# Norm tiles issued four at a time, and the GLA preparation split into a shared part and two head pairs

## The chip, the cores and the metric

The kernel runs on all 8 cores of one Trainium2 chip. Each core works on its own part of the batch (one prompt, sixteen decode samples) with no exchange between cores. The metric is the time of one execution on the device in microseconds, that of the slowest core.

## The reference

One step of a hybrid decoder layer. `x` is a prompt of 16 meta tokens and 2048 tokens per core, plus 16 single-token samples, all of width 1024:

```python
h = rmsnorm(x, norm_mix)                       # x * rsqrt(mean(x*x) + eps) * w
(qa, ka, va, za, ba, aa, qb, kb, vb, rb, lrb, gate_a, gate_b) = split(h @ w_in)
# branch A: causal conv, silu, gated delta rule with 4 heads (chunked)
# branch B: gated linear attention (GLA), 4 heads, key 128, value 256
lg = log_sigmoid(lrb @ w_gk2 + b_gk) / 16      # log decay per token and key channel
Bc = cumsum(lg)                                # within a chunk
attn = causal(q * exp(Bc)) @ (k * exp(-Bc)).T
o = (q * exp(Bc)) @ S + attn @ v
S = S * exp(Bc_last) + (k * exp(Bc_last - Bc)).T @ v
# a sample instead does one recurrent step: S = S*exp(lg) + k v^T ; o = q S
x = x + (sig(gate_a)*(o_a' @ w_a_out) + sig(gate_b)*(o_b' @ w_b_out)) @ w_o
h = rmsnorm(x, norm_ffn)
x = x + (gelu(causal_dwconv3(h @ w_up)) * (h @ w_gate)) @ w_down
y = rmsnorm(x, norm_final)
```

The new recurrent states and convolution tails are outputs as well.

## The kernel before

**Tiling.** The 2080 columns of a core (16 meta tokens, 2048 prompt tokens, 16 samples) are 18 token tiles: tile 0 has 16 rows, tiles 1 to 16 have 128, tile 17 holds the 16 samples. The kernel runs stage after stage, with a barrier of all engines between stages: norm of x (`norm_tiles`, first call), convolution and projections of branch A, the delta rule, projections of branch B, GLA, output gates, mixing, output projection with the residual, the second norm (`norm_tiles`, second call), the feed-forward part with the last norm in its last job.

**Order and waits.** Every instruction goes through a helper (`ACT`, `COPY`, `TT`, `STT`, `MM`, `TR`, `DMA`), so the profile shows helper lines: L223 is an activation, L227 and L228 a copy on ScalarE and VectorE, L231 `TT`, L239 `STT`, L242 a matmul, L245 a transpose by TensorE. Engines issue in program order. A wait is put in wherever a tracked object was last written by another engine or, off TensorE, by the same one. A PSUM bank is one tracked object (`PT[bank]`), and every access to it, a read too, is booked as a write: two engines that use different columns of one bank still take turns in program order. `DMA` puts transfers in turn on the SP and the ScalarE queue; a transfer issued from ScalarE stands in that engine's instruction order.

**`norm_tiles`.** For each of the 18 tiles: `get_x` (in the first call a DMA of 512 KB into one of two buffers `xst`; in the second call the rows are on chip), a Square with row sum on ScalarE into the scratch `jk`, a small Copy, Ln and Exp that give 1/rms in `nst`, an `STT` on VectorE that writes the scaled rows to `hb` (two buffers), eight transposes on TensorE into bank `bank0 + ti % 2`, and one copy of the bank to `hT` or `h2T`, on VectorE for even tiles and on ScalarE for odd ones. Program order is tile after tile.

**GLA.** `interleave` takes several generators and advances each to its next `yield` in turn, in rounds, until all are finished; so it writes the program order. For tile `ti` it interleaves three:

- `gla_rec(ti)`: round 0, twelve matmuls (`khat`·v into bank 6 or 7, `qt`·S and `atm`·v into bank 2+h); round 1, state update `gS` on VectorE; 2, `gSbf` copies on ScalarE; 3, four Squares `ojk` with row sum and a copy to `gsc`; 4, Ln and Exp on `gsc`; 5, `gon` on VectorE; 6, eight transposes; 7, copies to `obT`.
- `gla_prep(ti + 1)`, 13 rounds: 0, the gate matmul (`wgk`,`lrbT`, f32, bank 0); 1, Exp to `ltok`; 2, Ln on `ltok`; 3, suffix-sum matmul (`ltok`,`c_trisuf`, bank 0) and four transposes of k into bank 1; 4, Exp to `eE`; 5, `khat` on VectorE (reads bank 1) and the prefix-sum matmuls (`c_tris`,`ltok`, one per head, bank 2+h); 6 to 9, the three Exps `eB`, `eNB`, `gcol` of one head each; 10, `gqt` and `gkt`; 11, the attention matmul of each head (bank 2+h); 12, the masked `gatm`.
- `dec_gla(ti - 1)`, one sample, 12 rounds: for each of 4 heads, first the DMA of its state `Sg` (128 KB, on the ScalarE queue), the matmul of the row of v (`vtok`,`sel_b`, bank 1) and its scaled copy `gtmp` on ScalarE; then `Sgn` on VectorE; then two f32 matmuls (`decqb`,`Sgn`, bank 1), the copy `odecb` on ScalarE and the DMA of the new state out.

Before the loop, `gla_prep(0)` runs alone. The loop has 17 iterations; the first has no `dec_gla`, the last no `gla_prep`.

Of the kernel before, what the change touches and what calls it, by code (L numbers as in the profile page):

```python
# [7 lines left out]
F32 = mybir.dt.float32  # L8
# [4 lines left out]
D = 1024  # L13
# [181 lines left out]
def build(stage=99, dbg=None):  # L195
# [16 lines left out]
    with st:  # L212
# [9 lines left out]
        def ACT(out, in_, func, reads=(), writes=(), **kw):  # L222
            return em.op("act", lambda e: e.activation(out=out, in_=in_, func=func, **kw), reads, writes)  # L223
# [14 lines left out]
        def STT(out, in0, scalar, in1, op0, op1, reads=(), writes=()):  # L238
            return em.op("dve", lambda e: e.scalar_tensor_tensor(out=out, in0=in0, scalar=scalar, in1=in1, op0=op0, op1=op1), reads, writes)  # L239
# [4 lines left out]
        def TR(out, in_, ident, reads=(), writes=()):  # L244
            return em.op("pe", lambda e: e.transpose(out, in_, ident), reads, writes)  # L245
# [62 lines left out]
        def tile_src(ti):  # L308
# [3 lines left out]
                return I["xs"][0:16, :]  # L312
            return I["xp"][128 * (ti - 1):128 * ti, :]

        def norm_tiles(dstT, dstTT, get_x, nwt, Tnwt, bank0):
            mk = sb.mark()
            hb = [sb("hb%d" % i, [128, D], BF16) for i in range(2)]
            Thb = [T("hb%d" % i) for i in range(2)]
            jk = sb("jk", [128, D], BF16)
            Tjk = T("jk")  # L320
            st_ = sb("nst", [128, 18, 4], F32)
            Tst_l = [T("nst%d" % i) for i in range(18)]
            for ti in range(18):
                c0, n = TILES[ti]
                xa, xr = get_x(ti)
                Tst = Tst_l[ti]
                s = ti % 2
                ACT(jk[0:n, :], xa, AF.Square, xr, [Tjk, Tst], accum_out=st_[0:n, ti, 0:1])
                ACT(st_[0:n, ti, 3:4], eps_col[0:n, 0:1], AF.Copy, [], [Tst])
                ACT(st_[0:n, ti, 1:2], st_[0:n, ti, 0:1], AF.Ln, [], [Tst], scale=1.0 / D, bias=eps_col[0:n, 0:1])  # L330
                ACT(st_[0:n, ti, 2:3], st_[0:n, ti, 1:2], AF.Exp, [], [Tst], scale=-0.5)
                STT(hb[s][0:n, :], xa, st_[0:n, ti, 2:3], nwt[0:n, :], ALU.mult, ALU.mult, xr + [Tst, Tnwt], [Thb[s]])
                bk = bank0 + s
                for kc in range(8):
                    TR(pbf(bk)[:, kc * 128:kc * 128 + n], hb[s][0:n, kc * 128:(kc + 1) * 128], ident_b[0:n, 0:n], [Thb[s]], [PT[bk]])
# [6 lines left out]
        nw_bc = sb("nw_bc", [128, D], F32)  # L342
        Tnw = T("nw")
        DMA(nw_bc[:, :], I["norm_mix"][0:1, :].partition_broadcast(128), writes=[Tnw], own=Tnw)
        xst = [sb("xst%d" % i, [128, D], F32) for i in range(2)]
        Txst = [T("xst%d" % i) for i in range(2)]

        def get_x0(ti):
            c0, n = TILES[ti]
            s = ti % 2  # L350
            DMA(xst[s][0:n, :], tile_src(ti), writes=[Txst[s]], own=Txst[s])
            return xst[s][0:n, :], [Txst[s]]

# [625 lines left out]
        COPY("dve", sel_b[:, :], sel_f[:, :], [], [Tsel])  # L979
        em.barrier()  # L980
        sb.release(mk)
        ltok = sb("ltok", [128, 512], F32)
        Tlt = T("ltok")
        eE = sb("eE", [128, 512], F32)
        TeE = T("eE")
        khat_l = [sb("khat%d" % i, [128, 512], BF16) for i in range(2)]
        Tkh_l = [T("khat%d" % i) for i in range(2)]
        gsc = sb("gsc", [128, 16], F32)
        Tgsc = T("gsc")
        ojk2 = sb("ojk2", [128, 256], BF16)  # L990
# [27 lines left out]
        odecb = sb("odecb", [128, 8, 16], F32)  # L1018
        Todecb = T("odecb")

        def gla_prep(ti):
            c0, n = TILES[ti]
            cs = slice(c0, c0 + n)
            pb_ = ti % 2
            khat, Tkh = khat_l[pb_], Tkh_l[pb_]
            H = range(4)
            MM(PB[0][0:n, 0:512], lrbT[0:17, cs], wgk[0:17, :], True, True, [Tlrb, Twgk], [PT[0]])
            yield
            ACT(ltok[0:n, :], PB[0][0:n, 0:512], AF.Exp, [], [PT[0], Tlt], scale=-1.0)
            yield  # L1030
            ACT(ltok[0:n, :], ltok[0:n, :], AF.Ln, [], [Tlt], bias=eps_col[0:n, 2:3])
            yield
            MM(PB[0][0:n, 0:512], cn["c_trisuf"][0:n, 0:n], ltok[0:n, :], True, True, [Tlt], [PT[0]])
            for h in H:
                TR(pbf(1)[0:n, h * 128:(h + 1) * 128], obT[:, 4 + h, cs], ident_b[:, :], [Tqk[ti]], [PT[1]])
            yield
            ACT(eE[0:n, :], PB[0][0:n, 0:512], AF.Exp, [], [PT[0], TeE])
            yield
            TT("dve", khat[0:n, :], pbf(1)[0:n, 0:512], eE[0:n, :], ALU.mult, [TeE], [PT[1], Tkh])
            for h in H:  # L1040
                MM(PB[2 + h][:, 0:n], ltok[0:n, h * 128:(h + 1) * 128], cn["c_tris"][0:n, 0:n], True, True, [Tlt], [PT[2 + h]])
            yield
            for h in H:
                d_, TD, bk = gh[h], gh[h]["T"], 2 + h
                ACT(d_["eB"][:, 0:n], PB[bk][:, 0:n], AF.Exp, [], [PT[bk], TD["eB"]], bias=eps_col[:, 1:2])
                ACT(d_["eNB"][:, 0:n], PB[bk][:, 0:n], AF.Exp, [], [PT[bk], TD["eNB"]], scale=-1.0)
                ACT(d_["hb"][pb_]["col"][:, 0:1], PB[bk][:, n - 1:n], AF.Exp, [], [PT[bk], d_["hT"][pb_]["col"]])
                yield
            for h in H:
                d_, TD = gh[h], gh[h]["T"]  # L1050
                TT("dve", d_["hb"][pb_]["qt"][:, 0:n], obT[:, h, cs], d_["eB"][:, 0:n], ALU.mult, [Tqk[ti], TD["eB"]], [d_["hT"][pb_]["qt"]])
                TT("dve", d_["kt"][:, 0:n], obT[:, 4 + h, cs], d_["eNB"][:, 0:n], ALU.mult, [Tqk[ti], TD["eNB"]], [TD["kt"]])
            yield
            for h in H:
                d_, TD, bk = gh[h], gh[h]["T"], 2 + h
                MM(PB[bk][0:n, 128:128 + n], d_["kt"][:, 0:n], d_["hb"][pb_]["qt"][:, 0:n], True, True, [TD["kt"], d_["hT"][pb_]["qt"]], [PT[bk]])
            yield
            for h in H:
                d_, TD, bk = gh[h], gh[h]["T"], 2 + h
                TT("dve", d_["hb"][pb_]["atm"][0:n, 0:n], PB[bk][0:n, 128:128 + n], cn["c_m01"][0:n, 0:n], ALU.mult, [], [PT[bk], d_["hT"][pb_]["atm"]])  # L1060
            yield

        def gla_rec(ti):
            c0, n = TILES[ti]
            cs = slice(c0, c0 + n)
            pb_ = ti % 2
            khat, Tkh = khat_l[pb_], Tkh_l[pb_]
            H = range(4)
            for h in H:
                d_, TD, bk = gh[h], gh[h]["T"], 2 + h  # L1070
# [417 lines left out]
```

How the kernel before makes its waits and increments, by code:

```python
    def _wait(self, E, deps):  # L49
        kn = self.known[E]
        best = {}
        for d in deps:
            if d is None:
                continue
            key, sem, val = d
            if E == "pe" and key == "pe":
                continue
            if kn.get(key, 0) >= val:
                continue
            if key not in best or best[key][2] < val:
                best[key] = d
        for key, (k2, sem, val) in best.items():
            self.eng[E].wait_ge(sem, val)
            kn[key] = val
# [10 lines left out]
    def op(self, E, fn, reads=(), writes=()):  # L75
        self._wait(E, self._deps(reads, writes))
        inst = fn(self.eng[E])
        self.cnt[E] += 1
        inst.then_inc(self.sem[E], 1)
        tok = (E, self.sem[E], self.cnt[E])
        for t in reads:
            t.r[E] = tok
        for t in writes:
            t.w = tok
            t.r = {}
        self.nops += 1
        return inst
# [9 lines left out]
    def dma(self, Q, out, in_, reads=(), writes=(), own=None):  # L97
        self._wait(Q, self._deps(reads, writes))
        ds = self._dsem(own)
        inst = self.eng[Q].dma_start(out=out, in_=in_)
        ds[1] += 16
        inst.then_inc(ds[0], 16)
        tok = (ds[2], ds[0], ds[1])
        for t in reads:
            t.r[ds[2]] = tok
        for t in writes:
            t.w = tok
            t.r = {}
        self.nops += 1
        return inst
```

## Time and profile before

| | us |
|---|---|
| median of the 2 runs shown | 3084.81 (3013.82 and 3155.81) |
| profiled execution, its own time | 3006.69 |
| its span, slowest core | 3005.1 |
| spans of the 8 cores | 2985.1 to 3005.1 |

| Engine | busy us | share of the span |
|---|---|---|
| TensorE matmul | 1981.6 | 66% |
| TensorE weight load | 1109.1 | 37% |
| VectorE | 1186.1 | 39% |
| ScalarE | 1035.4 | 34% |
| GpSimd | 123.0 | 4% |

The page of the profile divides the span into slices and shows, by line and tile, how long each group of instructions was busy and what the engine waited for before it. Busy shares are means over very different stages, so the stage that a change touches has to be read by itself: its busy times and granted TensorE clock in a window, and its instructions in order of time. Of the two runs shown, the lower one is 7 us above the profiled execution.

### The profile page before, as it was taken

The numbers are of one execution on the slowest core, as the hardware profiler recorded it, in microseconds if no ns is written. First come the engines' busy times: TensorE is split into PE (matmuls) and PEld (weight loads), VectorE is DVE, ScalarE is ACT, GpSimd is POOL, SyncE is SP. The second block draws the span as 40 slices with busy tenths as digits, with TensorE's granted clock in tenths as the row PEclk, the third lists the DMA queues.
The fourth block names the chain that finished last, engine by engine and source line by source line (L and its number), as shares of the span: only waits on it lengthen the run. The fifth ranks groups of instructions, "written<-read, shape, count | busy, mean of one in ns | idle before, by whom it ended". The sixth has DMA issues, their size and how long they took to land.

```text
span 3005.1 us, 36769 instructions; the slowest of 8 cores (2985.1 to 3005.1 us)
## 1 busy us (share of the span) xinstructions
PE 1981.6 (66%) x9816; PEld 1109.1 (37%) x9816; DVE 1186.1 (39%) x2896; ACT 1035.4 (34%) x3222; POOL 123.0 (4%) x185
## 2 busy tenths in 40 slices
PE   1267546666666666976555558599462789898963
PEld 0133224434444443533333334255232444344420
DVE  1247744445444442223333322122132455555553
ACT  2358444444544443224444423122023212121123
POOL 0010100000000000000000000022000100000000
PEclk9999755555555555975555569799785899999985
DMA  2230000000000003101111130500401322121211
GB/s 68 70 43 1 1 10 8 15 8 15 15 8 15 15 8 47 22 3 38 41 41 41 41 74 8 91 1 1 142 8 15 46 32 32 25 39 25 29 50 74
DMA packets 92418, 94.97 MB, mean 32 GB/s; under 512 B 7390, under 2 KB 80862, under 8 KB 92118
## 3 DMA queue, kind: packets, MB, share of 16 engines
q0 software_dynamic: 45808, 37.28, 8.7%
q10 hardware_dynamic: 23294, 27.64, 3.0%
q1 hardware_dynamic: 23118, 27.71, 2.9%
q8 instruction: 88, 1.44, 0.2%
q14 instruction: 110, 0.90, 0.1%
HBM read 107.36 MB, written 22.52 MB: 43 GB/s over the span
## 4 chain that ended last, share of the span: by engine, by line
PE 52%; ACT 15%; DVE 13%; DMA 9%; issue 9%; ACTq 1%; DVEq 1%; POOL 0%; SPq 0%; POOLq 0%
PE pb L242 50%; DVE cv L239 3%; PE pb L245 3%; DMA Sg<-sg 2%; DVE cvf L239 2%; DMA wgb<-w_in 1%; DMA wo<-w_o 1%; DVE hb L239 1%; ACT jk L223 1%; DMA xst<-xp 1%; DMA wsl<-w_in 1%; ACT ojk L223 1%; ACT A L227 1%; ACT gu L223 1%; ACT cvf L223 1%
## 5 line engine op out<-in xcount | busy, mean ns | idle before, releaser
L242 PE MATMUL pb<-h2T,wsl 128*128 128x416 bf16 x1760 | 333.9, 354 | 74.2 <-DVE aT L231 59.5
L242 PE MATMUL pb<-hT,wsl 128*128 128x416 bf16 (+1 forms) x1320 | 249.8, 352 | 58.6 <-DMA wsl<-w_in 38.2
L242 PEld LDWEIGHTS pb<-h2T,wsl 128*128 128x128 bf16 x1760 | 177.2, 101 | 229.2 <-issue 103.9
L242 PE MATMUL pb<-wsl,aT 128*128 128x512 bf16 (+1 forms) x792 | 191.4, 403 | 34.3 <-DVE x L231 30.6
L242 PEld LDWEIGHTS pb<-hT,wsl 128*128 128x128 bf16 (+1 forms) x1320 | 131.9, 101 | 175.8 <-issue 81.6
L231 DVE TENSOR_TENSOR x<-x,pb 128x512 f32<-128x512 f32 (+1 forms) x180 | 123.5, 686 | 163.8 <-PE pb L242 163.8
L227 ACT ACTIVATE preF<-pb 128x416 f32<-128x416 f32 x110 | 57.1, 520 | 316.7 <-PE pb L242 316.7
L245 PE MATMUL pb<-ident_b,hb 128*128 128x128 bf16 (+1 forms) x288 | 33.8, 291 | 153.8 <-DVE hb L239 153.8
L242 PE MATMUL pb<-decqb,Sgn 128*128 128x1 f32 x256 | 60.0, 338 | 111.7 <-ACT gSbf L227 25.3
L242 PEld LDWEIGHTS pb<-wsl,aT 128*128 128x128 bf16 (+1 forms) x792 | 77.0, 100 | 149.2 <-issue 68.5
L231 DVE TENSOR_TENSOR sg<-pb,sg 128x416 f32<-128x416 f32 x80 | 47.4, 592 | 195.8 <-ACT sg L223 106.2
L242 PE MATMUL pb<-B,A 128*128 128x128 bf16 (+1 forms) x264 | 65.5, 292 | 85.0 <-ACT ojk L223 78.2
L242 PEld LDWEIGHTS pb<-decqb,Sgn 128*128 128x128 f32 x256 | 57.4, 312 | 133.3 <-issue 133.3
L239 DVE SCALAR_TENSOR_TENSOR cvf<-preF,wcfT,cvf 128x2064 f32<-128x2064 f32 x44 | 104.2, 2369 | 4.6
L223 ACT ACTIVATE sg<-pb 128x416 f32<-128x416 f32 x80 | 41.4, 518 | 171.4 <-PE pb L242 171.4
L239 DVE SCALAR_TENSOR_TENSOR Sgn<-Sg,gdec,gtmp 128x256 f32<-128x256 f32 x64 | 31.0, 484 | 171.9 <-DMA Sg<-sg 80.6
L231 DVE TENSOR_TENSOR aT<-gu,pb 128x416 bf16<-128x416 bf16 x110 | 64.6, 588 | 81.8 <-PE pb L242 51.6
L239 DVE SCALAR_TENSOR_TENSOR derr<-pb,dbc,dvb 128x1 f32<-128x1 f32 x64 | 13.9, 217 | 209.9 <-PE pb L242 209.9
L242 PE MATMUL pb<-A,B 128*128 128x128 bf16 (+1 forms) x332 | 79.8, 275 | 22.2 <-DVE P L231 19.6
L242 PE MATMUL pb<-wo,mixT 128*128 128x512 bf16 (+1 forms) x288 | 65.1, 390 | 41.4 <-DMA wo<-w_o 41.4
L231 DVE TENSOR_TENSOR P<-pb,P 128x128 bf16<-128x128 f32 (+1 forms) x332 | 74.2, 280 | 40.7 <-PE pb L242 40.3
L223 ACT ACTIVATE gu<-cvf 128x2080 bf16<-128x2080 f32 x22 | 42.6, 1938 | 136.7 <-DVE cvf L239 136.7
(365 smaller groups left out, 3738.8 us busy)
## 6 DMA issues: line engine op xcount, KB each, us to landing
wsl<-w_ffn_in POOLq DMA_DIRECT2D x22, 512.0 KB, 6.0
wsl<-w_in POOLq DMA_DIRECT2D x10, 1024.0 KB, 13.7
Sg<-sg ACTq DMA_DIRECT2D x64, 128.0 KB, 2.0
ng_s<-Sgn SPq DMA_DIRECT2D x64, 128.0 KB, 1.7
wsl<-w_ffn_out POOLq DMA_DIRECT2D x6, 768.0 KB, 7.0
xst<-xp ACTq DMA_DIRECT2D x8, 512.0 KB, 3.7
xst<-xp SPq DMA_DIRECT2D x8, 512.0 KB, 4.6
Sd<-sd SPq DMA_DIRECT2D x16, 256.0 KB, 2.9
```

The source lines that it names most:

```text
L223: return em.op("act", lambda e: e.activation(out=out, in_=in_, func=func, **kw), reads, writes)
L227: return em.op("act", lambda e: e.activation(out=out, in_=in_, func=AF.Copy), reads, writes)
L231: return em.op(E, lambda e: e.tensor_tensor(out=out, in0=in0, in1=in1, op=op), reads, writes)
L239: return em.op("dve", lambda e: e.scalar_tensor_tensor(out=out, in0=in0, scalar=scalar, in1=in1, op0=op0, op1=op1), reads, writes)
L242: return em.op("pe", lambda e: e.matmul(out, lhsT=lhsT, rhs=rhs, start=start, stop=stop), reads, writes)
L245: return em.op("pe", lambda e: e.transpose(out, in_, ident), reads, writes)
```

## The change

Three edits.

1. `norm_tiles` becomes a generator per tile, run by a new `run_window` with four generators at a time. `run_window` fills up to four, advances each by one step per round, and fills again only when some have finished; as all four start together they finish together, so the program order is by batches of four tiles: four `get_x`, four Squares with their Copies, four Lns, four Exps, four `STT`, four sets of eight transposes, four copies. `hb` has four buffers, and the banks are `bank0` to `bank0 + 3`. In the first call `xst` has four buffers.
2. `gla_prep` is split into `gla_shared` (gate matmul, `ltok`, suffix sum, k transposes, `eE`, `khat`; 6 rounds) and `gla_heads` (prefix-sum matmuls, Exps, `gqt`/`gkt`, attention matmul, `gatm`; 5 rounds, the three Exps of both heads in one). `ltok` has two buffers, `khat` three.
3. The loop of tile `ti` interleaves `gla_rec(ti)`, `gla_heads(ti + 1)` for heads 0 and 1, the same for heads 2 and 3, `gla_shared(ti + 2)`, `dec_gla(ti - 1)`. Before the loop stand `gla_shared(0)`, `gla_shared(1)` and both `gla_heads(0)`.

```diff
+        def run_window(make_gen, items, width):
+            items = list(items)
+            active = []
+            nxt = 0
+            while active or nxt < len(items):
+                while len(active) < width and nxt < len(items):
+                    active.append(make_gen(items[nxt]))
+                    nxt += 1
+                keep = []
+                for g in active:
+                    try:
+                        next(g)
+                        keep.append(g)
+                    except StopIteration:
+                        pass
+                active = keep
...
-            hb = [sb("hb%d" % i, [128, D], BF16) for i in range(2)]
+            NB = 4
+            hb = [sb("hb%d" % i, [128, D], BF16) for i in range(NB)]
...
-            for ti in range(18):
+            def gen(ti):
                 c0, n = TILES[ti]
                 xa, xr = get_x(ti)
                 Tst = Tst_l[ti]
-                s = ti % 2
+                s = ti % NB
+                yield
                 ACT(jk[0:n, :], xa, AF.Square, xr, [Tjk, Tst], accum_out=st_[0:n, ti, 0:1])
                 ACT(st_[0:n, ti, 3:4], eps_col[0:n, 0:1], AF.Copy, [], [Tst])
+                yield
                 ACT(... AF.Ln ...)
+                yield
                 ACT(... AF.Exp ...)
+                yield
                 STT(hb[s][0:n, :], xa, st_[0:n, ti, 2:3], nwt[0:n, :], ...)
+                yield
                 bk = bank0 + s
                 for kc in range(8):
                     TR(pbf(bk)[:, kc * 128:kc * 128 + n], hb[s][...], ...)
+                yield
                 COPY("act" if ti % 2 else "dve", dstT[:, :, c0:c0 + n], ...)
+                yield
+            run_window(gen, range(18), NB)
...
-        xst = [sb("xst%d" % i, [128, D], F32) for i in range(2)]
+        xst = [sb("xst%d" % i, [128, D], F32) for i in range(4)]
...
-            s = ti % 2
+            s = ti % 4
...
-        ltok = sb("ltok", [128, 512], F32)
+        ltok_l = [sb("ltok%d" % i, [128, 512], F32) for i in range(2)]
-        khat_l = [sb("khat%d" % i, [128, 512], BF16) for i in range(2)]
+        khat_l = [sb("khat%d" % i, [128, 512], BF16) for i in range(3)]
...
-        def gla_prep(ti):
+        def gla_shared(ti):
+            MM(PB[0][0:n, 0:512], lrbT[0:17, cs], wgk[0:17, :], ...)
+            yield
+            ACT(ltok[0:n, :], PB[0][0:n, 0:512], AF.Exp, ...)
+            yield
+            ACT(ltok[0:n, :], ltok[0:n, :], AF.Ln, ...)
+            yield
+            MM(PB[0][0:n, 0:512], cn["c_trisuf"][0:n, 0:n], ltok[0:n, :], ...)
+            for h in range(4):
+                TR(pbf(1)[0:n, h * 128:(h + 1) * 128], obT[:, 4 + h, cs], ...)
+            yield
+            ACT(eE[0:n, :], PB[0][0:n, 0:512], AF.Exp, ...)
+            yield
+            TT("dve", khat[0:n, :], pbf(1)[0:n, 0:512], eE[0:n, :], ...)
+            yield
+
+        def gla_heads(ti, heads):
+            H = heads
             for h in H:
                 MM(PB[2 + h][:, 0:n], ltok[...], cn["c_tris"][0:n, 0:n], ...)
             yield
             for h in H:
                 ACT(d_["eB"] ...); ACT(d_["eNB"] ...); ACT(... "col" ...)
-                yield
+            yield
             for h in H:
                 TT("dve", ... "qt" ...); TT("dve", ... "kt" ...)
             yield
...
-        interleave([gla_prep(0)])
+        interleave([gla_shared(0)])
+        interleave([gla_shared(1)])
+        interleave([gla_heads(0, (0, 1)), gla_heads(0, (2, 3))])
         for ti in range(17):
-            interleave([gla_rec(ti), gla_prep(ti + 1) if ti + 1 < 17 else None, dec_gla(ti - 1) if ti >= 1 else None])
+            interleave([gla_rec(ti),
+                        gla_heads(ti + 1, (0, 1)) if ti + 1 < 17 else None,
+                        gla_heads(ti + 1, (2, 3)) if ti + 1 < 17 else None,
+                        gla_shared(ti + 2) if ti + 2 < 17 else None,
+                        dec_gla(ti - 1) if ti >= 1 else None])
```

## Rows read from the trace of the kernel before

**Rows 1.** Windows: us, busy and count of PE, PEld, DVE, ACT, POOL; clock; DMA

```profile
34.00:134.00 100.00, 16.54 (x136) 12.67 (x136) 27.67 (x27) 40.70 (x98) 0.00 (x0) 1.00 0.30 87
1355.00:1773.00 418.00, 236.79 (x944) 155.67 (x942) 143.33 (x425) 175.19 (x627) 0.15 (x1) 0.52 0.13 42
2221.00:2302.00 81.00, 16.90 (x144) 12.96 (x144) 28.11 (x27) 41.02 (x100) 0.00 (x0) 0.52 0.02 7
```

**Rows 2.** Timeline, first norm: start, us, engine, line, op, tiles [idle before <-releaser]

```profile
68.84 1.05 ACT L223 ACTIVATE jk<-xst 128x1024 bf16<-128x1024 f32 x1
...
70.08 0.20 ACT L223 ACTIVATE nst<-eps_col 128x1 f32<-128x1 f32 x1
...
71.14 1.28 DVE L239 SCALAR_TENSOR_TENSOR hb<-xst,nst,nw_bc 128x1024 bf16<-128x1024 f32 x1 [4.58 <-ACT nst L223]
...
72.57 1.01 PE L245 MATMUL pb<-ident_b,hb 128*128 128x128 bf16 x8 [4.74 <-DVE hb L239]
73.69 0.69 DVE L228 COPY hT<-pb 128x1024 bf16<-128x1024 bf16 x1 [1.26 <-PE pb L245]
```

**Rows 3.** Timeline, second norm: an Exp and the Square that follows it

```profile
2233.01 0.20 ACT L223 ACTIVATE nst<-nst 128x1 f32<-128x1 f32 x1
2233.12 1.04 ACT L223 ACTIVATE jk<-x 128x1024 bf16<-128x1024 f32 x1
```

**Rows 4.** Transfers from 30 to 140 us: GB/s in 40 slices; issues

```profile
GB/s 7 207 66 226 89 0 30 243 112 0 0 210 171 0 0 195 186 0 0 110 238 36 6 34 225 122 0 6 207 168 0 0 186 194 4 0 24 0 0 107
...
xst<-xp ACTq DMA_DIRECT2D x8, 512.0 KB, 3.7
```

**Rows 5.** Timeline, GLA: first recurrence matmul of iteration 1 and of iteration 15

```profile
1351.64 0.42 PE L242 MATMUL pb<-vtok,khat 128*128 128x256 bf16 x1
...
1717.35 0.37 PE L242 MATMUL pb<-vtok,khat 128*128 128x256 bf16 x1
```

**Rows 6.** Timeline, GLA: iteration 7 from its first weight load to the next

```profile
1508.70 0.29 PEld L242 LDWEIGHTS pb<-vtok,khat 128*128 128x128 bf16 x1
...
1511.56 2.07 PE L242 MATMUL pb<-wgk,lrbT 17*128 17x512 f32 x2
...
1514.05 0.47 ACT L223 ACTIVATE gtmp<-pb,decqb 128x256 f32<-128x256 f32 x1 [4.73 <-PE pb L242]
...
1516.99 2.05 PE L242 MATMUL pb<-ltok,c_trisuf 128*128 128x512 f32 x2 [0.57 <-ACT odecb L227]
...
1519.07 0.20 ACT L223 ACTIVATE gsc<-eps_col 128x1 f32<-128x1 f32 x1
...
1519.94 0.48 ACT L223 ACTIVATE gtmp<-pb,decqb 128x256 f32<-128x256 f32 x1 [0.66 <-PE pb L242]
...
1521.77 1.66 DVE L239 SCALAR_TENSOR_TENSOR gon<-pb,gsc,onB_bc 128x256 bf16<-128x256 f32 x4
...
1522.40 2.04 PE L242 MATMUL pb<-c_tris,ltok 128*128 128x128 f32 x8 [2.61 <-DVE gon L239]
1523.34 0.68 DVE L231 TENSOR_TENSOR khat<-pb,eE 128x512 bf16<-128x512 bf16 x1
...
1525.25 0.17 ACT L227 ACTIVATE odecb<-pb 128x2 f32<-128x2 f32 x1 [3.87 <-PE pb L242]
...
1531.56 0.33 ACTq L100 DMA_DIRECT2D Sg<-sg  x1
...
1533.91 0.48 DVE L239 SCALAR_TENSOR_TENSOR Sgn<-Sg,gdec,gtmp 128x256 f32<-128x256 f32 x1 [2.12 <-DMA Sg<-sg]
...
1535.28 0.29 PEld L242 LDWEIGHTS pb<-vtok,khat 128*128 128x128 bf16 x1
```

**Rows 7.** Timeline, GLA: first Exps of two heads that follow each other

```profile
1348.42 0.36 ACT L223 ACTIVATE eB<-pb,eps_col 128x128 f32<-128x128 f32 x1
...
1349.31 0.36 ACT L223 ACTIVATE eB<-pb,eps_col 128x128 f32<-128x128 f32 x1
```

**Rows 8.** Timeline, GLA: the gate matmul pair of iteration 13

```profile
1668.14 1.12 PE L242 MATMUL pb<-wgk,lrbT 17*128 17x512 f32 x2
```

More of the change, by code:

```diff
@@ L313, in tile_src @@
             return I["xp"][128 * (ti - 1):128 * ti, :]
+        def run_window(make_gen, items, width):
[14 more added lines that the diff above has]
+                active = keep
         def norm_tiles(dstT, dstTT, get_x, nwt, Tnwt, bank0):
+            NB = 4
             mk = sb.mark()
-            hb = [sb("hb%d" % i, [128, D], BF16) for i in range(2)]
-            Thb = [T("hb%d" % i) for i in range(2)]
+            hb = [sb("hb%d" % i, [128, D], BF16) for i in range(NB)]
+            Thb = [T("hb%d" % i) for i in range(NB)]
             jk = sb("jk", [128, D], BF16)
@@ L344, in build @@
         DMA(nw_bc[:, :], I["norm_mix"][0:1, :].partition_broadcast(128), writes=[Tnw], own=Tnw)
-        xst = [sb("xst%d" % i, [128, D], F32) for i in range(2)]
-        Txst = [T("xst%d" % i) for i in range(2)]
+        xst = [sb("xst%d" % i, [128, D], F32) for i in range(4)]
+        Txst = [T("xst%d" % i) for i in range(4)]
         def get_x0(ti):
             c0, n = TILES[ti]
-            s = ti % 2
+            s = ti % 4
             DMA(xst[s][0:n, :], tile_src(ti), writes=[Txst[s]], own=Txst[s])
@@ L981, in build @@
         sb.release(mk)
-        ltok = sb("ltok", [128, 512], F32)
-        Tlt = T("ltok")
+        ltok_l = [sb("ltok%d" % i, [128, 512], F32) for i in range(2)]
+        Tlt_l = [T("ltok%d" % i) for i in range(2)]
         eE = sb("eE", [128, 512], F32)
         TeE = T("eE")
-        khat_l = [sb("khat%d" % i, [128, 512], BF16) for i in range(2)]
-        Tkh_l = [T("khat%d" % i) for i in range(2)]
+        khat_l = [sb("khat%d" % i, [128, 512], BF16) for i in range(3)]
+        Tkh_l = [T("khat%d" % i) for i in range(3)]
         gsc = sb("gsc", [128, 16], F32)
@@ L1019, in build @@
         Todecb = T("odecb")
-        def gla_prep(ti):
+        def gla_shared(ti):
             c0, n = TILES[ti]
             cs = slice(c0, c0 + n)
-            pb_ = ti % 2
-            khat, Tkh = khat_l[pb_], Tkh_l[pb_]
-            H = range(4)
+            khat, Tkh = khat_l[ti % 3], Tkh_l[ti % 3]
+            ltok, Tlt = ltok_l[ti % 2], Tlt_l[ti % 2]
             MM(PB[0][0:n, 0:512], lrbT[0:17, cs], wgk[0:17, :], True, True, [Tlrb, Twgk], [PT[0]])
@@ L1033, in gla_prep @@
             MM(PB[0][0:n, 0:512], cn["c_trisuf"][0:n, 0:n], ltok[0:n, :], True, True, [Tlt], [PT[0]])
-            for h in H:
+            for h in range(4):
                 TR(pbf(1)[0:n, h * 128:(h + 1) * 128], obT[:, 4 + h, cs], ident_b[:, :], [Tqk[ti]], [PT[1]])
@@ L1039, in gla_prep @@
             TT("dve", khat[0:n, :], pbf(1)[0:n, 0:512], eE[0:n, :], ALU.mult, [TeE], [PT[1], Tkh])
+            yield
+        def gla_heads(ti, heads):
+            c0, n = TILES[ti]
+            cs = slice(c0, c0 + n)
+            pb_ = ti % 2
+            ltok, Tlt = ltok_l[ti % 2], Tlt_l[ti % 2]
+            H = heads
             for h in H:
@@ L1066, in gla_rec @@
             pb_ = ti % 2
-            khat, Tkh = khat_l[pb_], Tkh_l[pb_]
+            khat, Tkh = khat_l[ti % 3], Tkh_l[ti % 3]
             H = range(4)
```

## Prediction

> **What bounds the kernel now.** I read the busy shares first, then windows over the stages that the diff touches, then those stages in order of time. No engine bounds any of the three. In both norms and in GLA the reader is to see that even the busiest engine idles for most or much of the window: ScalarE has 41 of 100 us in the first norm and 41 of 81 in the second, TensorE 237 of 418 in GLA [rows 1]. What sets the time there is the chain of one instruction waiting for another in program order, so the question for each edit is what the new program order puts behind what. The mean granted clock of 0.52 in GLA says that TensorE mostly runs at the lower of its two levels, 1.2 GHz [rows 1].
>
> **Norms: before.** A tile is a serial chain: Square at 68.84, VectorE's `hb` at 71.14 (2.3 later), transposes at 72.57 (1.43 later), the copy out at 73.69 (1.12 later) [rows 2]. An odd tile's copy stands ahead of the next Square on ScalarE, an even tile's does not. 18 tiles take 100 us in the first norm (about 5.7 each, with exposed transfers) and 81 in the second (4.5 each) [rows 1].
>
> **Norms: after.** In a batch of four, Square and Copy of one tile occupy ScalarE for 1.24 us up to the Copy's start [rows 2], and an activation that waits for nothing starts 0.11 after a short one before it [rows 3]: 1.35 per tile, 5.4 for four. Four Lns and Exps, also free of each other, add 1.2, by the same 0.1 to 0.2 spacing. Then VectorE needs four `hb` of 1.28, some 1.2 apart: three more steps, 3.6. From the last `hb` to its transposes and copy it is 1.43 + 1.12, and the copy on ScalarE holds the next batch's Squares for 0.9. Sum 5.4 + 1.2 + 3.6 + 2.55 + 0.95 = 13.7 per batch, 3.4 per tile. The even tiles' copies hide behind the last transposes. Second norm: three batches at 13.7, the first at 15 (a table load of 1.3, there before too), the last two tiles 7: 63 against 80.5, **gain 17.5**. VectorE's 28 us of work stay below that.
>
> First norm: of four transfers two go by ScalarE's queue, and there they stand behind the odd tiles' copies of the batch before. They are issued some 13.7 into the batch (0.35 each), and a transfer takes 3.7 to land [rows 4]; the second Square of the batch waits for it about 1.7. So 13.7 + 0.7 + 1.7 = 16.1, I take 16.3 per batch. The first batch now starts four transfers of 512 KB at once (three of x and the weight row). The best slice of that stretch moves 243 GB/s [rows 4], 2.15 us per transfer; the last lands near 42 instead of 38, so the batch takes 17.4. Sum 17.4 + 3 x 16.3 + 7.2 = 73.5 against 102: **gain 28**, bounds 25 and 31. The Trainium skill ("DMA: Bandwidth & Descriptors", sections Specifications and Issuing engines are not separate DMA queues) says that transfers of all issuing engines interleave on the same 16 DMA engines, and gives an HBM limit of about 358 GB/s for a core; this trace shows at most 243. By the page's rate the four would land 3 us sooner and the gain would be 31.
>
> **GLA: one iteration before.** From its first recurrence weight load (t = 0) to the next it takes 26.58; the mean over iterations 1 to 15 is 365.7 / 14 = 26.1 [rows 5, 6]. Seen from t = 0: gate matmul 2.86, `gtmp` of the first sample head 5.35, end of the Squares (`gsc`) 10.37, second `gtmp` 11.24, `gon` 13.07, `khat` 14.64, `odecb` 16.55, last state transfer issued 22.86, its `Sgn` 25.21, next iteration 26.58 [rows 6]. Head Exps (0.89 per head [rows 7]) lie in the tail, beside the waits for state transfers, 2.35 from issue to `Sgn` [rows 6]. That is cheap cover.
>
> **GLA: one iteration after.** Round 0 puts the eight prefix-sum matmuls (2.04 [rows 6]) before the gate matmul: gate at 4.9, `gtmp` at 2.86 + 2.04 + 2.49 = 7.4. `gtmp` is ahead of the head Exps on ScalarE, so these can't use the idle time before it; all twelve now follow it, 4 x 0.89 = 3.56. Behind them stand `ltok`, `gSbf` and the four Squares, 5.02 as before from `gtmp` to `gsc` [rows 6]: 7.4 + 3.56 + 5.02 = 16.0. The attention matmuls of round 3 use banks 2 to 5, which the Squares of the same round touch just before; TensorE waits for the last Square, and the suffix-sum matmul is queued behind: it starts at 16.3 instead of 8.3. It costs 2.95 to the second `gtmp` [rows 6]: 19.25. The next state transfer, issued at 16.0, is hidden. `gon` follows `gtmp` by 1.83 before, where VectorE was held by a late state; I take 1.1 (between bare Ln and Exp, 0.8, and 1.83): 20.35. `khat` 1.57 later [rows 6], 21.9. Here the split gains nothing: the sample's matmuls write bank 1, which `khat` reads, so they still wait for it, and `odecb` comes 1.91 after it [rows 6], 23.8. Then two heads are left, each a transfer of 0.07 + 2.35 and from `Sgn` 1.37 to the end of its matmuls and 0.45 more to `odecb`: `Sgn` at 26.2, `odecb` 28.0, `Sgn` 30.45, next iteration 31.8. The prefix sums and Exps that left the tail (2.0 and 3.6) leave bare transfer waits behind; before, they hid there.
>
> The dense stretch of TensorE at the iteration's start grows from 4.7 to 7 us. At the low level the gate pair takes 2.07 [rows 6]; in 4 of 14 iterations it took 1.12 to 1.46, as in [rows 8], because the clock had risen to its full level (2.4 GHz) during the stretch. With two us more matmul work ahead of its end this will happen more often. Bounds: nothing gained (0), or prefix sums and gate both at half their time, (2.04 + 2.07) / 2, plus the shorter v-row matmul, less the 0.25 that the mean before has already: 2.4 at most with the low-level iteration as the base. I take 1.1, half way. So 31.8 - 1.1 = 30.7 against 26.1: **4.6 more, 14 times, +64**; bounds 14 x 3.3 = +46 and 14 x 5.7 = +80.
>
> Around it: `gla_shared(1)` runs alone ahead of the loop with nothing beside it, 2.07 + 2.05 for its matmuls [rows 6] and some 2.4 for Exp, Ln and transposes, +6.5; iteration 0, without samples, I make 1.7 shorter; iteration 15 has no shared part and comes out even; iteration 16 is as before. The third `khat` and second `ltok` buffer cost nothing: they are memory, with no wait that any row shows. GLA in all **+69** (bounds +51 and +85).
>
> **Sum.** Against the profiled execution's own 3006.7: -28 - 17.5 + 69 = +23, **3030 us**. The median shown, 3084.8, is that of two runs 142 apart; the lower, 3013.8, is near the profiled execution and is what I compare with.
>
> **Rivals.**
>
> A. The head work does leave the path, as the two-tile look-ahead would allow: TensorE fills the idle time it has (181 of 418 us [rows 1]) and an iteration stays at 26.1. For it: `ltok` is a whole iteration early. Against it: the Exps are behind `gtmp` in program order. Time 3006.7 - 45.5 + 5 = 2966, within 2%. Chance 0.08.
>
> B. GLA gets truly shorter, because what the split takes from between `gon` and the sample's matmuls (2.04 [rows 6]) comes off each iteration and more Exps overlap: 3.1 off, 23.0 per iteration, 14 x 3.1 = 43: 2923, faster. It decides from 1.4 off per iteration (2946). Against: `khat` and bank 1. Chance 0.04.
>
> C. The norm batches do not overlap. If four tiles in lockstep hold the engines as long as four in turn (each Square waiting for the Copy and statistics of the tile before it), both norms keep their 5.7 and 4.5 per tile, and the 45.5 us are not there: 3006.7 + 69 = 3076, slower by 2.3%. It decides once the norms give less than 9 us. For it: all of these go through one `jk` and one engine. Against: [rows 3], where a Square starts before the Exp ahead of it is done. Chance 0.08.
>
> **How the numbers follow.** The forecast has 0.80. Its own range: GLA bounds and norm bounds together give 3009 to 3050; with the 7 us between the profiled execution and the other undisturbed run, 3000 to 3057. That leaves out A, B and C, 0.20 in all, so it is also the range. About 2% is what a measurement of this kernel can tell from no change: limits 2946 and 3067. Faster is B, 0.04; slower is C, 0.08; the rest, 0.88, is no measurable change: two real effects of opposite sign.
>
> **What would show it.** Norm windows of about 74 and 63 us; between batches of the first a wait for `xst`. In GLA, iterations of 30 to 32 us; the suffix-sum matmul at 16 from the iteration's start, after the last `ojk`; twelve head Exps in one run behind `gtmp`; `Sgn` matmuls released by `khat`; more gate pairs near 1.1. I am wrong if iterations are at 26 or less (A, B), if norm windows stay near 100 and 81 (C), or if the twelve Exps start before the first `gtmp`.

## The result, and the profile after

The changed kernel takes 3034.6 us in the median of 43 runs, the kernel before 3011.6 in 42; the ratio is 1.007, 95% interval 1.0054 to 1.0086. So the change costs 0.7%, and with this many runs that is clear of zero. Some executions of either kernel are disturbed and take up to several per cent longer; the ratios and intervals here and below leave them out. The profiled execution of the changed kernel has a span of 3031.9 us against 3005.1 (its slowest core is core 1, before it was core 7; the spans of the cores of one kernel lie up to 22 us apart). Over all eight cores the mean span grew by 26 us, from 2995.9 to 3021.8.

The table gives three stages of those two cores, in us from the start of the span. A norm is taken from its first Square to the first transfer of the next stage, which waits for the barrier.

| | before | after | difference |
|---|---|---|---|
| first norm | 34.2 to 136.6 | 34.7 to 113.0 | -24.1 |
| GLA, gate matmul of tile 0 to the next stage's first weight transfer | 1323.0 to 1772.9 | 1297.7 to 1817.0 | +69.5 |
| second norm | 2221.8 to 2302.5 | 2263.7 to 2326.7 | -17.7 |
| sum | | | +27.7 |

The three stages that were edited account for the 26.8 us between the spans, to within 1 us. The first norm differs between cores: taken core by core it became 23 to 29 us shorter, 26.8 in the mean. The second became 17.6 to 17.7 us shorter on each. The page of the changed kernel, its first lines with the span and the busy shares:

```profile
span 3031.9 us, 36766 instructions; the slowest of 8 cores (3010.2 to 3031.9 us)
## 1 busy us (share of the span) xinstructions
PE 1974.6 (65%) x9816; PEld 1107.2 (37%) x9816; DVE 1192.4 (39%) x2896; ACT 1025.1 (34%) x3222; POOL 120.9 (4%) x185
```

Matmul, VectorE and ScalarE instruction counts are those of before, and the busy times agree to within 1%. The same work is done; only waiting has moved.

Windows over the first norm (without its last 3 us), iterations 1 to 14 of GLA, and the second norm, in the columns of [rows 1]:

```profile
34.00:110.00 76.00, 15.53 (x128) 11.90 (x128) 24.79 (x25) 36.58 (x98) 0.00 (x0) 1.00 0.38 119
1332.00:1762.00 430.00, 207.38 (x840) 136.64 (x839) 136.88 (x378) 156.17 (x560) 0.00 (x0) 0.54 0.11 34
2263.00:2328.00 65.00, 16.90 (x144) 12.96 (x144) 26.99 (x27) 37.42 (x100) 0.00 (x0) 0.52 0.04 12
```

ScalarE now works 37 of 65 us of the second norm, against 41 of 81 before; in iterations 1 to 14 of GLA TensorE works 207 of 430. In the kernel before it worked 212 of 365 in the same fourteen iterations (window 1352:1717; the window of [rows 1] is longer, up to the end of the stage). The norms became denser and GLA thinner.

The timeline of GLA in the changed kernel, one iteration from its first weight load at 1484.78 to the next, with the instructions that answer to [rows 6]:

```profile
1484.78 0.29 PEld L242 LDWEIGHTS pb<-vtok,khat 128*128 128x128 bf16 x1
...
1487.50 1.91 PE L242 MATMUL pb<-c_tris,ltok 128*128 128x128 f32 x8
1489.35 2.07 PE L242 MATMUL pb<-wgk,lrbT 17*128 17x512 f32 x2
...
1491.84 0.47 ACT L223 ACTIVATE gtmp<-pb,decqb 128x256 f32<-128x256 f32 x1 [6.39 <-PE pb L242]
1492.21 0.36 ACT L223 ACTIVATE eB<-pb,eps_col 128x128 f32<-128x128 f32 x1
...
1495.70 0.17 ACT L223 ACTIVATE gcol3b<-pb 128x1 f32<-128x1 f32 x1
...
1500.41 0.20 ACT L223 ACTIVATE gsc<-eps_col 128x1 f32<-128x1 f32 x1
1500.46 0.27 PE L242 MATMUL pb<-gqt3b,gkt 128*128 128x128 bf16 x1 [0.30 <-ACT ojk L223]
...
1500.52 2.02 PE L242 MATMUL pb<-ltok,c_trisuf 128*128 128x512 f32 x2
...
1504.57 1.66 DVE L239 SCALAR_TENSOR_TENSOR gon<-pb,gsc,onB_bc 128x256 bf16<-128x256 f32 x4
1506.14 0.68 DVE L231 TENSOR_TENSOR khat<-pb,eE 128x512 bf16<-128x512 bf16 x1
1506.97 0.99 PE L242 MATMUL pb<-decqb,Sgn 128*128 128x1 f32 x4 [3.68 <-DVE khat L231]
...
1514.65 0.48 DVE L239 SCALAR_TENSOR_TENSOR Sgn<-Sg,gdec,gtmp 128x256 f32<-128x256 f32 x1 [3.77 <-DMA Sg<-sg]
...
1516.02 0.29 PEld L242 LDWEIGHTS pb<-vtok,khat 128*128 128x128 bf16 x1
```

Three readings. `gtmp` waits 6.39 us for TensorE, which has the recurrence matmuls, the prefix sums and the gate pair ahead of it, and all head Exps run from 1492.21 to 1495.87, behind it. The last attention matmul waits for the last Square (`ojk`), and the suffix-sum matmul follows it at 15.7 us into the iteration, where it was at 8.3 [rows 6]. The matmuls of the second sample head wait for `khat` (3.68 us). Iterations 1 to 14 take 30.74 us on average (1331.89 to 1762.18), against 26.1 [rows 5]; the eight cores have means of 30.67 to 30.74, and of 25.9 to 26.1 before.

### The profile page after: what moved, and what is told of

The parts are those of the page before. It is cut to its first block, busy times and chain, and to the rows that moved or that the text cites. A ratio compares the mean times of both kernels' runs of the same rounds, so it can differ in the third digit from the quotient of the medians.

```text
span 3031.9 us, 36766 instructions; the slowest of 8 cores (3010.2 to 3031.9 us)
## 1 busy us (share of the span) xinstructions
PE 1974.6 (65%) x9816; PEld 1107.2 (37%) x9816; DVE 1192.4 (39%) x2896; ACT 1025.1 (34%) x3222; POOL 120.9 (4%) x185
## 4 chain that ended last, share of the span: by engine, by line
PE 53%; ACT 16%; DVE 14%; issue 9%; DMA 8%; ACTq 1%; DVEq 1%; POOL 0%; SPq 0%; POOLq 0%
PE pb L242 50%; PE pb L245 3%; DVE cv L239 3%; DVE cvf L239 2%; DMA wgb<-w_in 1%; DMA Sg<-sg 1%; ACT ojk L223 1%; DMA wo<-w_o 1%; ACT jk L223 1%; DMA xst<-xp 1%; DMA wsl<-w_in 1%; DVE hb L239 1%; ACT A L227 1%; ACT gu L223 1%; ACT cvf L223 1%
## 5 line engine op out<-in xcount | busy, mean ns | idle before, releaser
L242 PEld LDWEIGHTS pb<-h2T,wsl 128*128 128x128 bf16 x1760 | 177.4, 101 | 233.9 <-issue 109.0
L242 PE MATMUL pb<-decqb,Sgn 128*128 128x1 f32 x256 | 58.5, 332 | 156.1 <-DVE khat L231 51.6
L223 ACT ACTIVATE gu<-cvf 128x2080 bf16<-128x2080 f32 x22 | 42.6, 1937 | 136.6 <-DVE cvf L239 136.6
```

Of the source, the lines that this page charges most:

```text
L242: return em.op("pe", lambda e: e.matmul(out, lhsT=lhsT, rhs=rhs, start=start, stop=stop), reads, writes)
```

## The experiments

Each kernel ran in alternation with the kernel before. "Iterations" are always iterations 1 to 14 of GLA on the profiled core, read as the mean distance between the first recurrence matmuls. In the six of these kernels where all eight cores were read (`khat` later, sample first, states ahead, undivided with the sample first, heads late, Exps in one clump) the means of the cores lie within 0.4 us of each other, so these figures are firmer than the times of a few runs.

### The norm edit alone

The kernel before with edit 1 of the change (`run_window`, `norm_tiles`, four `xst`) and nothing of edits 2 and 3.

> The kernel before with the norm edit alone (batches of four, four xst and hb buffers); GLA as before. My theory: the two norm windows give back 28 and 17.5 us, so the time is 45 us below the kernel before (ratio 0.985), and GLA iterations stay at 26.1 us. Rival, the batches cost or gain something elsewhere too (another phase of the TensorE clock in the stages that follow): a ratio over 0.99 or under 0.98 with the same windows.

Ratio 0.9857 (0.976 to 0.996), fastest runs 2962.2 against 3007.4: 45 us less. The first norm ends at 109.0 (28 less than before from its first Square), the second takes 62.9. The mean GLA iteration is 26.0. Both terms are as forecast. From the end of the first norm to the first Square of the second it takes 2088.8 us, against 2085.2 before, and 702.7 against 702.6 after the second norm, so no gain or loss above 4 us came with it elsewhere. The interval of the ratio is wide: one of the four runs compared took 3003.3, the other three 2962.2 to 2965.0.

### The GLA split alone

The kernel before with edits 2 and 3, `norm_tiles` and `xst` as before.

> The kernel before with the GLA split alone; norms as before. My theory: iterations of 30.7 us against 26.1 (14 times), 6.5 us of the shared part of tile 1 alone before the loop, 69 us in all (ratio 1.023). Rival, that part of the loss comes with the norm edit (later stages) and GLA by itself costs less: under 55 us.

The two runs compared, of four, took 3077.7 and 3081.2, most of those of the kernel before 3007 to 3010: 70 us more. Iterations 30.76 on average. With the run before, the two edits add: -45 and +70 make +25, and +23 was measured.

### `khat` one round later

```diff
             ACT(eE[0:n, :], PB[0][0:n, 0:512], AF.Exp, [], [PT[0], TeE])
             yield
+            yield
             TT("dve", khat[0:n, :], pbf(1)[0:n, 0:512], eE[0:n, :], ALU.mult, [TeE], [PT[1], Tkh])
```

> The changed kernel with one empty round before khat, so khat stands in round 6, behind the matmuls of the second sample head in program order. My theory: those matmuls no longer wait for khat through bank 1 and start 2 us sooner, as do the transfers behind them; iterations of 28.8 instead of 30.7 us, 27 us less in all than the changed kernel (ratio to the kernel before 0.998). Rival, the wait for khat is only where the delay is seen and the row of gon, transposes and obT copies sets the time anyway: under 8 us less (ratio 1.005).

Four of the five runs compared took 2997.2 to 3000.5, the fifth 3030.3; ratio 0.9954 (0.989 to 1.002). Iterations take 28.43 on average, 2.3 less than the changed kernel. The waits of the sample's matmuls for `khat` add up to 4.1 us in these fourteen iterations, against 51.6 in the changed kernel. So the wait through bank 1 was real and on the path: half of the 4.6 us that an iteration had lost came back by moving one VectorE instruction behind the sample's matmuls.

### The sample first in each round

```diff
-            interleave([gla_rec(ti),
+            interleave([dec_gla(ti - 1) if ti >= 1 else None,
+                        gla_rec(ti),
                         gla_heads(ti + 1, (0, 1)) ..., gla_heads(ti + 1, (2, 3)) ...,
-                        gla_shared(ti + 2) if ti + 2 < 17 else None,
-                        dec_gla(ti - 1) if ti >= 1 else None])
+                        gla_shared(ti + 2) if ti + 2 < 17 else None])
```

> The changed kernel with the sample's generator first in each round instead of last; the same instructions. My theory, that the loss is one of program order (gtmp behind the gate matmul with the twelve head Exps behind gtmp, the second state transfer behind the Squares): gtmp starts 0.6 us into the iteration, the head Exps as soon as the prefix sums are there, the transfers sooner; I work out iterations of 24.5 to 25.5 us, 75 to 85 us less than the changed kernel (ratio 0.98 to 0.983). Rival, that the loss is the wait of the attention matmuls for the Squares, which stays in this order: iterations of 29 us or more, ratio over 0.997.

Fastest runs 2936.8 and 2938.0, ratio 0.9737 (0.962 to 0.985), some 95 us below the changed kernel with the same instructions. Iterations take 24.35 on average. Both are slightly better than the range that I had worked out. The timeline of this kernel, one iteration from its first recurrence matmul at 1428.70:

```profile
1428.97 0.47 ACT L223 ACTIVATE gtmp<-pb,decqb 128x256 f32<-128x256 f32 x1 [0.72 <-PE pb L242]
...
1431.96 0.37 ACT L223 ACTIVATE eB<-pb,eps_col 128x128 f32<-128x128 f32 x1 [2.52 <-PE pb L242]
...
1433.08 2.07 PE L242 MATMUL pb<-wgk,lrbT 17*128 17x512 f32 x2
...
1436.69 0.33 ACTq L100 DMA_DIRECT2D Sg<-sg  x1
...
1440.84 2.02 PE L242 MATMUL pb<-ltok,c_trisuf 128*128 128x512 f32 x2
...
1453.02 0.39 PE L242 MATMUL pb<-vtok,khat 128*128 128x256 bf16 x1
```

`gtmp` is out 0.3 us into the iteration, so the head Exps start at 3.3, once the first prefix sums are there, and run beside the gate pair, and the second state is asked for before the Squares. The suffix sum still waits behind the Squares (12.1), which the rival named as the loss. That wait alone can't have been it, since the rival asked for iterations of 29 us or more. The run moves several things at once; what each is worth it doesn't tell.

### State transfers ahead

```diff
-        Sg = [sb("Sg%d" % i, [128, 256], F32) for i in range(2)]
+        Sg = [sb("Sg%d" % i, [128, 256], F32) for i in range(4)]
...
         def dec_gla(b):
+            for h in range(4):
+                DMA(Sg[h][:, :], I["sg"][b, h], writes=[TSg[h]], own=TSg[h], q="act")
             for h in range(4):
-                DMA(Sg[s][:, :], I["sg"][b, h], writes=[TSg[s]], own=TSg[s])
```

> The changed kernel with four state buffers Sg, and all four state transfers of a sample issued in its first round. My theory, that the transfers of the last two heads lie bare at the end of each iteration of the changed kernel: in its trace Sgn of the fourth head starts 1.6 us after gtmp where 0.65 is bare, Sgn of the third 1.1; so 1.2 to 1.5 us less per iteration, 18 to 24 us in all (ratio to the kernel before near 1.000). Rival, that the four transfers (0.33 us each on the ScalarE queue, together in front of the first gtmp) only move the wait: under 8 us less than the changed kernel (ratio 1.005).

Ratio 1.0008 (0.997 to 1.005), iterations 29.17 on average, 1.57 less than the changed kernel; fastest run 3004.3. That is what was expected, at its upper end. In this kernel's timeline the fourth head's `Sgn` follows its `gtmp` at once, and the third's still waits for VectorE's place behind an `obT` copy:

```profile
1440.88 0.47 ACT L223 ACTIVATE gtmp<-pb,decqb 128x256 f32<-128x256 f32 x1 [1.08 <-PE pb L242]
1441.94 0.48 DVE L239 SCALAR_TENSOR_TENSOR Sgn<-Sg,gdec,gtmp 128x256 f32<-128x256 f32 x1
...
1444.60 0.47 ACT L223 ACTIVATE gtmp<-pb,decqb 128x256 f32<-128x256 f32 x1 [0.67 <-PE pb L242]
1445.24 0.48 DVE L239 SCALAR_TENSOR_TENSOR Sgn<-Sg,gdec,gtmp 128x256 f32<-128x256 f32 x1 [2.82 <-ACT gtmp L223]
```

### Undivided preparation, sample first

The norm edit, `gla_prep` as before, and

```diff
-            interleave([gla_rec(ti), gla_prep(ti + 1) if ti + 1 < 17 else None, dec_gla(ti - 1) if ti >= 1 else None])
+            interleave([dec_gla(ti - 1) if ti >= 1 else None, gla_rec(ti), gla_prep(ti + 1) if ti + 1 < 17 else None])
```

> The norm edit, the GLA preparation undivided as in the kernel before, and the sample's generator first in each round. It asks if the division is worth anything once the order is mended. My theory, that the gain of the sample-first order comes from gtmp and the transfers standing ahead and not from the division: the head Exps go back beside the transfer waits, iterations of 23 to 24.5 us, time within 12 us of the divided kernel in that order, about 2930 (ratio 0.973 to 0.977). Rival, that the division is what lets the sample-first order work: iterations of 25.5 us or more, ratio over 0.98.

Ratio 0.979 (0.969 to 0.988), from two runs only, 2929.5 and the profiled one at 2962.1, so the time is weakly measured. The trace is clear: iterations of 23.86 us on average (23.8 to 24.0 on the eight cores), 0.5 less than with the divided preparation in the same order (24.2 to 24.4). The division is not what made the sample-first order fast.

### Norm tiles evenly spaced

```diff
             while active or nxt < len(items):
-                while len(active) < width and nxt < len(items):
+                rnd += 1
+                if rnd % 2 and len(active) < width and nxt < len(items):
...
                 s = ti % NB
                 yield
+                for _ in range(pre):     # 4 in the first norm, 0 in the second
+                    yield
...
-            run_window(gen, range(18), NB)
+            run_window(gen, range(18), (8 + pre) // 2)
```

with six `xst` buffers in the first norm; GLA as before.

> The norm edit alone as in the first experiment, but one tile starts every second round instead of four at once (in the first norm its transfer four rounds before its Square, six xst buffers); GLA as before. My theory, that the batches of four leave ScalarE idle while VectorE and TensorE drain, and that ScalarE's 2.5 us per tile is then the bound: norm windows of 50 to 55 and 60 to 66 us, 20 to 27 us less than with batches (ratio to the kernel before 0.977 to 0.979). Rival, the waits between the four engines' steps in a round eat it: within 6 us of the batches (ratio 0.985).

Ratio 0.9714 (0.970 to 0.973): 2922.7 to 2925.4, 40 us below the batches, where 20 to 27 were expected. The windows are 51 us (35.1 to 86.0) and 47 us (2172.2 to 2219.4), and ScalarE works 38 and 39 us of them, so it is close to being the bound there. The timeline of this kernel's first norm, two Squares and what stands between them on ScalarE:

```profile
55.29 1.04 ACT L223 ACTIVATE jk<-xst 128x1024 bf16<-128x1024 f32 x1
...
56.24 0.19 ACT L223 ACTIVATION_READ_ACCUMULATOR jk<-xst 128x1 f32 x1
56.52 0.20 ACT L223 ACTIVATE nst<-eps_col 128x1 f32<-128x1 f32 x1
56.63 1.01 ACT L227 ACTIVATE hT<-pb 128x1024 bf16<-128x1024 bf16 x1
...
57.53 0.28 ACT L223 ACTIVATE nst<-nst,eps_col 128x1 f32<-128x1 f32 x1
57.91 0.20 ACT L223 ACTIVATE nst<-nst 128x1 f32<-128x1 f32 x1
58.02 1.04 ACT L223 ACTIVATE jk<-xst 128x1024 bf16<-128x1024 f32 x1
```

No wait is left in it. A batch of four leaves ScalarE idle while four `hb` and the last transposes pass (3.49 and 1.36 us before the two copies of the first batch of the changed kernel); spaced tiles fill that time with the next tile's Square. In the first norm this kernel also asks for each transfer four rounds earlier, with six buffers. The second norm has no such transfers, so its 16 us, 62.9 to 47, come from the spacing alone; in the first the two aren't separated. Both windows came out below the ranges that I had expected, and no run shows which wait I had counted too many.

### Head work late

The changed kernel with

```diff
             H = heads
+            for _ in range(5):
+                yield
             for h in H:
                 MM(PB[2 + h][:, 0:n], ltok[0:n, h * 128:(h + 1) * 128], cn["c_tris"][0:n, 0:n], ...)
```

> The changed kernel with five empty rounds before each gla_heads, so that the prefix sums stand in round 5 and the head Exps in round 6, where the undivided preparation had them; the shared part still one tile further ahead. My theory, that the loss came from moving the prefix sums and Exps to the front: iterations come back to 25.5 to 27.5 us, 50 to 70 us less than the changed kernel (ratio to the kernel before 0.983 to 0.99). Rival, that the loss is in the shared part running a tile ahead or in khat: iterations stay at 29 us or more (ratio over 0.998).

The iterations lie between the two ranges, and the ratio is on the rival's side: 1.002 (0.997 to 1.007), iterations 28.82 on average, 1.9 less than the changed kernel, but 2.7 more than before. So the move of this work to the front was worth under half of the loss, and with the work late something else in the divided form costs 2.7. The timeline shows a candidate, on ScalarE's side:

```profile
1432.92 0.17 ACT L227 ACTIVATE odecb<-pb 128x2 f32<-128x2 f32 x1 [3.88 <-PE pb L242]
1432.98 0.36 ACT L223 ACTIVATE eB<-pb,eps_col 128x128 f32<-128x128 f32 x1
...
1435.65 0.36 ACT L223 ACTIVATE eB<-pb,eps_col 128x128 f32<-128x128 f32 x1
1436.54 0.34 ACTq L100 DMA_DIRECT2D Sg<-sg  x1
```

All twelve Exps stand in one round, ahead of the next state transfer, which is issued 3.6 us after `odecb`. In the kernel before, one head's Exps stood between `odecb` and the transfer, 1.0 us, and the next heads' ran beside it. Its timeline at the same place:

```profile
1551.18 0.17 ACT L227 ACTIVATE odecb<-pb 128x2 f32<-128x2 f32 x1 [4.16 <-PE pb L242]
1551.25 0.36 ACT L223 ACTIVATE eB<-pb,eps_col 128x128 f32<-128x128 f32 x1
...
1552.15 0.34 ACTq L100 DMA_DIRECT2D Sg<-sg  x1
...
1554.16 0.36 ACT L223 ACTIVATE eB<-pb,eps_col 128x128 f32<-128x128 f32 x1
```

### The Exps in one clump, in the kernel before

```diff
                 ACT(d_["hb"][pb_]["col"][:, 0:1], PB[bk][:, n - 1:n], AF.Exp, [], [PT[bk], ...])
-                yield
+            yield
```

> The kernel before with one line moved: the twelve head Exps of the undivided preparation stand in one round (6) instead of three per round in rounds 6 to 9. My theory, formed on the late-heads run: in one clump they stand ahead of the second state transfer on ScalarE's queue and push it back by 2.7 us, in one per round they lie beside the transfer waits; iterations of 28.3 to 29.3 us against 26.1, 35 to 50 us more in all (ratio 1.012 to 1.017). Rival, that the late-heads run was slow because its shared part stands a tile ahead and not by the clump: iterations of 26.5 or less, ratio under 1.003.

Iterations 29.08 on average, 2.96 more than before; three runs at 3053.2 to 3054.6 against 3007.1 to 3011.5 in four of six of the kernel before, 44 us more (ratio 1.010, interval 0.997 to 1.024, so the ratio alone leaves zero open; the iterations do not, and 14 times 2.96 is 41). In this kernel's timeline `odecb` stands at 1426.94 and the next state transfer at 1430.85, 3.9 us later, against 1.0 before: the 2.9 us between the two fit the 2.96 that an iteration grew by. The late-heads kernel has the same order but for the shared part, which runs a tile further ahead, and its iterations are as long, so with the heads late, running that part ahead costs next to nothing. The part of the diff that looks like tidying, one `yield` moved out of a loop, costs as much in the kernel before as the whole norm edit gives.

### All that helped, undivided and divided

The diffs of the evenly spaced norms, the sample first and the state transfers ahead together; once with `gla_prep` as before, once with the split.

> The three edits that helped, with the preparation undivided: norm tiles one every second round, sample first in each round, four state transfers of a sample issued together in its first round. My theory, that the parts add: 2929.5 of the sample-first run, 40 less by the even norms, and 10 to 18 less by the transfers (the last two are exposed by about 1 us each): 2871 to 2880, ratio 0.954 to 0.957. Rival, that the four issues of 0.33 us at the start of each iteration cost what they save: 2890, ratio 0.96.

> The same with the preparation divided as in the changed kernel. My theory, that the division brings nothing once the order is mended (24.3 us per iteration against 23.9, and 6.5 us before the loop): 5 to 15 us more than the undivided one, 2880 to 2892. Rival, that without transfer waits the tail has nothing to hide the Exps beside, and the division then wins: iterations of 22.5 us or less and a time below the undivided one.

Undivided: 2858.4 to 2860.3, ratio 0.946 (0.936 to 0.955), iterations 22.0 on average, 13 us better than the lower end of what I had expected, as the transfers ahead gave 1.9 per iteration and not 1. Divided: 2882.5 to 2895.9, ratio 0.955 (0.947 to 0.963), iterations 23.5. That is 26 us more than undivided in the medians, where I had expected 5 to 15; the rival, that the division wins, is out. The undivided kernel beats both kernels of this study, by 5.0% and 5.7% on the fastest runs. In the divided form the gain from the transfers is 0.8. I take it that the lengthened front stays on the path there; no run shows that by itself.

Two things were not tried. No kernel lets two engines use their halves of bank 1 without taking turns, nor the attention matmuls their banks beside the Squares; what these turns cost is known only by the changes of order above. And no kernel has the head Exps at the front with one head per round, so how much of the 4.6 us is the place and how much the clump stays open. The separate gains (2.3 by `khat`, 1.9 by the late place, 1.57 by the transfers) add up to more than 4.6 and overlap.

## Why the prediction was right or wrong

**The sum** was 3030 and the median is 3034.6, 23 us of increase both forecast and measured. That the two agree to the microsecond is luck in part: the profiled cores differ by 27, and errors inside the sum cancelled, as told below. **What was wrong** is the step from the sum to the chances. I wrote that about 2% is what a measurement of this kernel can tell from no change, with limits at 2946 and 3067, worked that out from no row, and gave "no measurable change" 0.88 and slower 0.08. With 43 and 42 runs the ratio is 1.007 and its interval reaches 0.16% to either side, so the +0.8% that I had forecast is a measurable loss. The forecast itself should have counted as "slower": its own range, 3000 to 3057 against a profiled 3006.7 and another run at 3013.8, had nearly all its weight above. Two shown runs 142 us apart said little about what some forty would resolve.

**Norms, after.** 45.5 forecast, 45 measured with the norm edit alone. In the changed kernel's profile the first norm gave 24 instead of 28. Part of that is the core: over the eight cores it gave 26.8 in the mean there and 28.8 in the norm-only kernel. On the profiled core the second Square of each batch waits for its transfer longer than forecast. Of the changed kernel's DMA issues from 30 to 150 us, those of `xst` on ScalarE's queue (count, KB each, median us to landing):

```profile
xst<-xp ACTq DMA_DIRECT2D x8, 512.0 KB, 6.1
```

And its list of waits on ScalarE from 34 to 110 us (sum in us, count, the longest one):

```profile
ACT jk L223 <- DMA xst<-xp: 15.6, 4, 6.0
```

6.1 us to land where I took 3.7 of [rows 4], measured with at most two tiles' transfers in flight; it was 5.1 in the norm-only run. The wait of 1.7 per batch was too short for that reason: it was 2.9 to 3.7, and these batches took 16.8, 16.8 and 17.7, not 16.3. The first batch was a slip of the sum. The Square that waits for its last transfer started at 42.1, as forecast, but what follows that Square in a batch takes 12.2 us more, so the batch took 19.7 (34.7 to 54.35) and not 17.4. The 243 GB/s in that working are also no ceiling: they are the mean of a slice of 2.75 us. In windows of 20 us of the same trace, slices of 0.5 us reach 385 to 442 GB/s, and in the kernel with evenly spaced norms one slice of 2.75 us has 417 (core 0), above both rates that the prediction uses. The Square spacing of 1.35 that decided rival C is there in each batch (43.47 against 42.12).

**GLA, one iteration.** Times from the iteration's start, forecast and measured in the iteration shown above. Its gate pair took 2.07 us, the low clock level, as the forecast had it before its correction:

| | forecast | measured |
|---|---|---|
| gate pair | 4.9 | 4.6 |
| first `gtmp` | 7.4 | 7.1 |
| end of Squares | 16.0 | 15.6 |
| suffix-sum matmul | 16.3 | 15.7 |
| second `gtmp` | 19.25 | 18.7 |
| `gon` | 20.35 | 19.8 |
| `khat` | 21.9 | 21.4 |
| `odecb` | 23.8 | 23.3 |
| last `Sgn` | 30.45 | 29.9 |
| next iteration | 31.8 | 31.2 |

The chain holds link by link. The gate pair starts 0.3 early, since the prefix sums start at 2.7 and not 2.86, and take 1.85 behind other matmuls and not 2.04. The experiments confirm two links by themselves: `khat` through bank 1 (2.3 us, where 1.9 stand between it and `odecb` in the sum) and bare transfers at the end (1.57).

**The clock correction.** I took 1.1 us. Of the 14 gate pairs, 9 took under 2.07 (1.14 to 1.52), against 4 before, and the mean granted clock of these iterations was 0.54 against 0.52, so the direction is right. The five iterations with a pair of 2.07 took 31.2 to 31.6, 31.4 in the mean, and the others 30.1 to 30.6; the mean of all, 30.74, is 0.7 below the five. The correction was 0.4 too large and the chain, 31.8, was 0.4 too long. That the errors cancelled, and 30.7 came out, is luck.

**Around the loop.** Preparation +6.5 forecast, +6.5 measured (gate of tile 0 to the first recurrence, 16.4 against 9.9). Iteration 0: 0.9 less, not 1.7. Iteration 15: 25.4 against 26.3, 0.9 less where I had it even. These two cancel as well, and GLA in all is 69.5 where 69 was forecast.

**Rivals.** A and B (iterations of 26 or less) and C (no overlap in the norms) did not occur. The program order that kept B's gain away is what the sample-first run changed, and then iterations did fall to 24.35, 1.8 below 26.1 where B decides from 1.4.

**What the prediction did not see** is which of the moved things costs. I named the place (the front) and the Exps' lost cover; the clump of twelve in one round was counted only as 3.56 us of ScalarE time on the path and never set apart from the move. By itself it costs 2.96 in the kernel before, at the late place; what it costs at the front isn't measured. The late-heads run pointed to it, against my expectation.

## What to carry to other kernels

In a stage where every engine idles a large part of the time, the order in which instructions stand in each queue is the schedule: write out one iteration as a chain of starts with durations from the trace, and do it once for the order before, to see which waits hide work. Put what starts a long round trip (a transfer, a chain over three engines) first in its round and spread independent work one piece per round beside it; a batch or a clump of like instructions holds back whatever is queued behind it. And count a forecast that is further from zero than the measurement can resolve as a change; how much it resolves depends on the number of runs, and is worked out and not assumed.

## What the runs showed of the hardware

Transfers of 512 KB issued in twos, 0.4 to 0.5 us apart, on ScalarE's queue, with others in flight on SP's, took a median of 5.1 us (norm-only kernel) and 6.1 us (changed kernel) to land, against 3.7 where they were issued singly [rows 4]. Those on SP's queue didn't slow down: 3.6 and 4.4 us, against 4.6 before. Eight f32 prefix-sum matmuls directly behind others took 1.91 us, 0.13 less than the 2.04 behind a wait [rows 6]. With all eight cores running, one core moved 417 GB/s over a slice of 2.75 us (evenly spaced norms, core 0, window 30:140).
